# One fp32 convolution unit in place of four, attention heads from the value unit on and five pieces apart, first tap on ScalarE

## What was changed

Three of the four fp32 units become split units, and one (unit 4) stays fp32. The heads are put into the side lane at the end of the last query unit, so that they begin during the value unit, and follow each other by five pieces. The `dt` series runs behind `xbc` unit 6. The first tap of the convolution, with its bias, goes from VectorE's `tensor_scalar` to ScalarE's `activation` (Identity with a scale and a bias); the other three taps run in one phase on VectorE. A condition on the first unit of the second block's convolution names another bank where bank 0 was in use just before.

```diff
-KEYS = 1
-FULL_XBC = (0, 2, 4, 6)
+KEYS = 3
+FULL_XBC = (4,)
...
-HEADS_APART = 4
+HEADS_APART = 5
+DT_BEHIND = 6
...
-            gens=([2, stage("rotary", 0, 3)] if i == 0 else []) + [("rope_q", i, [None] * (0 if i else 2) + ([0, None, 1] if i else [0, None, None, 1]))])
-    add("w_in", 0, 16, 1280, "U1", "ev_v", 0, nc=288, more=6656, nat=True, mode="nat",
-        gens=[8] + [attn1_stage(t, KEYS + HEADS_APART * t) for t in range(8)] + [1, stage("cums", 0, 2)])
+            gens=([2, stage("rotary", 0, 3)] if i == 0 else [10] if i == 3 else []) + [("rope_q", i, [None] * (0 if i else 2) + ([0, None, 1] if i else [0, None, None, 1]))] + ([attn1_stage(t, KEYS + HEADS_APART * t) for t in range(8)] + [1, stage("cums", 0, 2)] if i == 3 else []))
+    add("w_in", 0, 16, 1280, "U1", "ev_v", 0, nc=288, more=6656, nat=True, mode="nat")
...
-            gens2=([3] if i == 0 else []) + [stage("conv4", i, 5)] + ([stage("dt", 0, 6)] if i == 0 else [1] if i == 11 else []))
+            gens2=([3] if i == 0 else []) + [stage("conv4", i, 5)] + ([stage("dt", 0, 6)] if i == DT_BEHIND else [1] if i == 11 else []))
...
-                u.banks[gb % len(u.banks)] in front or u.ev == "ev_ca" and u.i == 0 and gb % 3 != 1):
+                u.banks[gb % len(u.banks)] in front or u.ev == "ev_ca" and u.i == 0 and gb % 3 != (0 if 0 in front else 1)):
...
# ScalarE, conv4
+            if ph == 0:
+                e.wait_ge(evx_d.sem, i + 1)
+                if i:
+                    e.wait_ge(c4_d.sem, c4_d.at(i - 1, "tc"))
+                for m in range(2):
+                    c = 2 * i + m
+                    af(TA[:, m, :], Z[i % 2][:, m, 27:27 + T], ACT.Identity, scale=vec("cw", 4 * c),
+                       bias=vec("cb", c)).then_inc(c4_a.sem)
...
# VectorE, conv4
-            if ph == 0:
-                if i:
-                    e.wait_ge(c4_d.sem, c4_d.at(i - 1, "tc"))
-                e.wait_ge(evx_d.sem, i + 1)
-            for k in (2 * ph, 2 * ph + 1):
+            if ph != 1:
+                return
+            for k in (1, 2, 3):
                 for m in range(2):
                     c = 2 * i + m
                     x = z[:, m, 27 + k:27 + k + T]
-                    if k == 0:
-                        ts(TA[:, m, :], x, vec("cw", 4 * c), vec("cb", c), MUL, ADD).then_inc(c4_d.sem)
+                    if k == 1:
+                        e.wait_ge(c4_a.sem, c4_a.at(i, f"k0m{m}"))
                     else:
                         e.wait_ge(c4_d.sem, c4_d.at(i, f"k{k - 1}m{m}"))
-                        stt(TA[:, m, :], x, vec("cw", 4 * c + k), TA[:, m, :], MUL, ADD).then_inc(c4_d.sem)
+                    stt(TA[:, m, :], x, vec("cw", 4 * c + k), TA[:, m, :], MUL, ADD).then_inc(c4_d.sem)
```

More of the change, by code:

```diff
@@ L693, in hybrid_block_kernel @@
     evx_d = steps("ev_xbc")
-    c4_d = steps("conv4_d", *[f"k{k}m{m}" for k in range(4) for m in range(2)], "tc")
-    c4_a = steps("conv4_a", "th", "out")
+    c4_d = steps("conv4_d", *[f"k{k}m{m}" for k in (1, 2, 3) for m in range(2)], "tc")
+    c4_a = steps("conv4_a", "k0m0", "k0m1", "th", "out")
     ssd_pe = steps("ssd_pe", *[x for s in SSD_PE for x in ({"xt": ["xt", "bc"]}.get(s, [s]))])
@@ L1532, in conv4 @@
         def conv4(i, ph):
-            if ph == 2:
+            if ph == 0:
[6 more added lines that the diff above has]
+                       bias=vec("cb", c)).then_inc(c4_a.sem)
+            elif ph == 2:
                 e.wait_ge(c4_d.sem, c4_d.at(i, "k3m1"))
@@ L2166, in conv4 @@
             z = Z[i % 2]
-            if ph > 1:
-                if ph == 3:
-                    e.wait_ge(c4_a.sem, c4_a.at(i, "th"))
-                    if i:
-                        e.wait_ge(c4_a.sem, c4_a.at(i - 1, "out"))
-                    stt(TC[:, :, :], TB[:, :, :], 1.0, TA[:, :, :], ADD, MUL).then_inc(c4_d.sem)
-                return
-            if ph == 0:
-                if i:
-                    e.wait_ge(c4_d.sem, c4_d.at(i - 1, "tc"))
-                e.wait_ge(evx_d.sem, i + 1)
-            for k in (2 * ph, 2 * ph + 1):
+            if ph == 3:
+                e.wait_ge(c4_a.sem, c4_a.at(i, "th"))
+                if i:
+                    e.wait_ge(c4_a.sem, c4_a.at(i - 1, "out"))
+                stt(TC[:, :, :], TB[:, :, :], 1.0, TA[:, :, :], ADD, MUL).then_inc(c4_d.sem)
+            if ph != 1:
+                return
+            for k in (1, 2, 3):
                 for m in range(2):
```

## The computation

```python
u = rmsnorm(h, g_mix[i])
proj = u @ w_in[i]
q, k, v, z, xbc, dt_raw, g_a, g_s = jnp.split(proj, offsets, axis=-1)
...
attn = sliding_window_sink_attention(q, k, v, sinks[i]).astype(x.dtype)
...
xbc = jax.nn.silu(causal_depthwise_conv(xbc, conv_w[i], conv_b[i])).astype(f32)   # 4 taps
xs, bm, cm = jnp.split(xbc, [D_INNER, D_INNER + SSM_GROUPS * D_STATE], axis=-1)
dt = jax.nn.softplus(dt_raw.astype(f32) + dt_bias[i].astype(f32))
a_neg = -jnp.exp(a_log[i].astype(f32))
y = ssd_chunked(xh, dt, a_neg, bm, cm)
```

## The kernel as it stood

| | |
|---|---|
| median time (lowest, highest) | 2728.64 us (2727.75, 2732.67) |
| the profiled execution: time, span | 2729.7 us, 2727.9 us |
| busy, TensorE matmul / VectorE / ScalarE | 2703.3 / 1961.0 / 1412.5 us |
| chain that ended last | TensorE 96% |
| granted TensorE clock | 0.997 of full speed |

### Profiler output for the unedited kernel

How to read it: one execution, slowest core, us unless ns; L and a number is a source line. 1 busy time by engine, 2 the same in 40 slices (tenths; PEclk the granted TensorE clock), 3 DMA queues, 4 the chain that set the end, 5 groups by cost and what they waited for, 6 DMA issues and landing times.

```text
span 2727.9 us, 41656 instructions
## 1 busy us (share of the span) xinstructions
PE 2703.3 (99%) x16606; PEld 2376.5 (87%) x16606; DVE 1961.0 (72%) x2946; ACT 1412.5 (52%) x2092; POOL 105.6 (4%) x197
## 2 busy tenths in 40 slices
PE   8999999999999999999999999999999999999998
PEld 7888888888888888888888899998888888888887
DVE  8668778667777766677766779877787775677764
ACT  6455556544555554455544552257565553455543
POOL 1320000000000000000000000000000000000000
PEclk9999999999999999999999999999999999999999
DMA  7566556655578888878866557973455555555554
GB/s 248 172 202 204 183 176 208 187 186 186 188 239 281 287 279 300 292 278 278 278 201 214 177 188 240 310 256 109 140 192 189 193 193 188 189 186 185 189 193 143
DMA packets 168914, 581.58 MB, mean 213 GB/s; under 512 B 20128, under 2 KB 26992, under 8 KB 168208
## 3 DMA queue, kind: packets, MB, share of 16 engines
q1 hardware_dynamic: 152368, 526.06, 58.0%
q0 software_dynamic: 16208, 52.85, 5.3%
q10 hardware_dynamic: 144, 0.01, 0.0%
HBM read 535.06 MB, written 43.09 MB: 212 GB/s over the span
## 4 chain that ended last, share of the span: by engine, by line
PE 96%; DMA 1%; DVE 1%; ACT 1%; SPq 0%; issue 0%; DVEq 0%; ACTq 0%
PE PS L973 95%; DMA raw<-in_w_in 1%; PE PS L1313 0%; DVE wl L1940 0%; DVE H L1940 0%; PE PS L1140 0%; DMA raw<-in_w_down 0%; ACT wh L1398 0%; PE PS L1181 0%; SPq L815 0%; PE PS L1371 0%; DVE CC L1940 0%; ACT Z L1398 0%; ACT SX2a L1398 0%; ACT TB L1398 0%
## 5 line engine op out<-in xcount | busy, mean ns | idle before, releaser
L1940 DVE TENSOR_TENSOR wl<-raw,wh 128x1024 fp32r<-128x1024 f32 (+3 forms) x888 | 1039.2, 1195 | 438.1 <-ACT wh L1398 436.1
L1398 ACT ACTIVATE wh<-raw 128x1024 fp32r<-128x1024 f32 (+3 forms) x888 | 894.7, 1031 | 525.3 <-PE PS L973 399.3
L973 PE MATMUL PS<-CHt,wh 128*128 128x512 f32 x2816 | 885.9, 395 | 0.0
L973 PE MATMUL PS<-BIGt,wh 128*128 128x512 f32 (+1 forms) x2816 | 755.9, 356 | 0.9 <-issue 0.6
L973 PE MATMUL PS<-AHt,wh 128*128 128x512 f32 (+1 forms) x2080 | 635.7, 386 | 10.2 <-DVE wl L1940 10.1
L973 PEld LDWEIGHTS PS<-CHt,wl 128*128 128x128 f32 x2816 | 529.0, 188 | 124.8
L973 PE MATMUL PS<-CHt,wl 128*128 128x256 f32 x2816 | 553.5, 278 | 0.0
L973 PEld LDWEIGHTS PS<-BIGt,wl 128*128 128x128 f32 x2304 | 435.5, 189 | 79.0 <-issue 0.2
L973 PE MATMUL PS<-BIGt,wl 128*128 128x256 f32 x2304 | 498.4, 279 | 0.0
L973 PEld LDWEIGHTS PS<-BIGt,wh 128*128 128x128 f32 x2816 | 435.1, 190 | 5.3 <-issue 3.8
L973 PEld LDWEIGHTS PS<-AHt,wl 128*128 128x128 f32 x1952 | 367.8, 188 | 80.0 <-issue 0.7
(11 more groups left out here) (311 smaller groups left out, 1634.1 us busy)
## 6 DMA issues: line engine op xcount, KB each, us to landing
raw<-in_w_up SPq DMA_DIRECT2D x264, 512.0 KB, 5.1
raw<-in_w_in SPq DMA_DIRECT2D x196, 512.0 KB, 4.2
raw<-in_w_down SPq DMA_DIRECT2D x132, 512.0 KB, 4.3
raw<-in_w_gate SPq DMA_DIRECT2D x88, 512.0 KB, 5.7
raw<-in_w_down SPq DMA_DIRECT2D x56, 384.0 KB, 3.5
PKR<-in_w_in SPq DMA_DIRECT2D x36, 512.0 KB, 5.3
parked_halves<-PKH POOLq DMA_DIRECT2D x36, 512.0 KB, 5.8
parked_halves<-PKL POOLq DMA_DIRECT2D x36, 512.0 KB, 7.2
```

Of the source, the lines that this page charges most:

```text
L973: return e.matmul(o, l, r, start=start, stop=stop, skip_group_check=True)
L1398: return e.activation(o, x, f, **k)
L1940: return e.tensor_tensor(o, x, y, op)
```

## Timing with the edit

Run time stayed within half a per cent, up by 0.24%.

| | before | after |
|---|---|---|
| median time (lowest, highest), 12 runs each | 2729.0 us (2727.75, 2732.67) | 2735.47 us (2732.52, 2739.71) |
| ratio to before, 95% interval | | 1.0024 [1.0016, 1.0031] |
| the profiled execution: time, span | 2729.7, 2727.9 us | 2735.4, 2733.6 us |
| busy, TensorE matmul / VectorE / ScalarE | 2703.3 / 1961.0 / 1412.5 us | 2699.4 / 1969.1 / 1437.3 us |
| chain that ended last, TensorE's share | 96% | 92% |

The change made the kernel 0.24% slower. TensorE's busy time fell by 3.9 us, so work did leave it, but the span grew by 5.7 us. The runs and windows that answer and the earlier trace rows follow. First TensorE in order of time in the changed kernel (start, us, what): the fp32 unit that stayed still takes 7.0 us a run (139.45 to 146.46 us).

A forecast was written before the change was run, and what follows sets the result against it. The prediction took TensorE to bound the kernel where the change acts. From 2728.6 us it took 8.4 us saved by the unit exchange and added 0.9 us of new waits, giving 2721.1 us, range 2719.4 to 2726.0.

The forecast's parts named there:

- Where the kernel is bound: Where the change acts, TensorE was taken as the limit, busy for all 20.00 us of both windows read.
- The gain of the exchange: On TensorE, three units going from fp32 (14.00 us) to split (11.2 us) were to save 8.4 us.
- The new waits: Added VectorE and ScalarE work, spread over some 170 us of convolution units, was to cost a few tenths to 2 us.
- The first tap: Moving 24 first taps was to take 10.0 us off VectorE and put an estimated 10 to 12 us on ScalarE.
- The strongest way to the other side: Late low parts: TensorE waits about 1 us at each of 12 new pieces, giving 2732 us; slower by over 0.2%: 0.06.

## Looking back

### Why the prediction was wrong

All stretch figures here are for TensorE from the value unit's first matmul to the first one of the attention output projection, 190.56 us before and 195.64 us in the changed kernel, in the profiled executions.

**Where the kernel is bound: right.** TensorE was taken to be the limit between 80 and 260 us, and in the kernel before it is never idle there. Work taken from it does count: with one fp32 unit in place of four and nothing else changed, the kernel took 2725.89 us against 2729.11 us.

**The gain of the exchange: right in kind, sized too large.** Three units at 14.00 us for three at 11.2 us were to save 8.4 us. The fp32 units measured 13.83 us each. The split units took 11.5 us each where the units were changed alone (34.41 us for three more), in part because they are entered again after every group of a head's matmuls: the first 512-column matmul after such a group lasts 0.50 us in the row of the trace against 0.40 us otherwise. The exchange alone gave back 7.1 us; in the changed kernel, less the time lost to the clock, 6.7 us.

**The new waits: the step that failed.** "A few tenths to 2 us" were expected, 0.9 us in the sum, because VectorE and ScalarE had room on average and the heads, five pieces apart, would lie more evenly. In the changed kernel TensorE stood idle for 8.65 us of this stretch, 7.4 us of it for the probabilities of five heads. From 82 to 250 us VectorE was busy for 124.5 of 168 us and ScalarE for 107.5: there was room, but it was not where the heads stood. (The room before was read from two windows of 20 us, as 11.34 to 17.98 us busy for VectorE and 9.33 to 14.18 us for ScalarE; over all nine from 80 to 260 us it is 9.55 to 17.98 and 5.86 to 14.18 us.) ScalarE took up its program in order (the last head's scaling stood ready for 1.53 us behind a convolution's output, a tap and another head's output), and a head is a chain through VectorE, ScalarE and TensorE with one phase to a piece. A convolution unit has four pieces, and the convolution behind it puts its first tap and last output, its other taps, its tanh and its closing product into the first to the fourth of them. Heads five apart drift through all four steps. Three heads whose probabilities fell in the first or third step waited 5.3 us behind taps, a tanh or an output that itself waits for another engine; the two in the fourth step never waited. The other 2.1 us are two heads that waited for late splits with no convolution step ahead of them.

**The main cause, therefore, is where the heads fall, not how much work there is.** With the heads four pieces apart and all else of the change kept, the kernel took 2725.59 us with 0.52 us idle when every head's probabilities fell in the step of the closing product. It took 2734.55 us with 10.35 us idle when the first head began one piece later, in the step of the first tap, and 2728.01 us with 5.30 us idle, 1.93 us of them late low parts, when it began two pieces later, in the step of the other taps. These three have the same work and the same spacing, and neither an earlier nor a later start explains their order; one piece is worth up to 9.0 us. Part by part: putting the heads back into their old places, which is the third of these kernels, took the changed kernel from 2735.47 to 2728.01 us, putting the first tap back took it to 2731.37 us, and putting the four fp32 units back left it at 2734.58 us, 0.9 us lower and not clear of the noise. The exchange of units, with the waits that come with it, thus took 3.2 us off where the heads kept their places and nothing that can be told from noise where they drift. With the four fp32 units the same drifting heads cost only 3.12 us of idle time: the number of splits is not the cause by itself, but with fewer of the long fp32 pieces a head in a bad step has less time to catch up.

**The first tap: a mechanism was missed.** Moving it was priced as busy time, 10.0 us off VectorE and an estimated 10 to 12 us onto ScalarE. ScalarE's row is 589 ns, so 14 us for 24, and busy time was not what hurt. The other three taps became one block of 2.46 us on VectorE, with the tanh on ScalarE behind it. Where the heads drift the move cost 4.1 us, of which 2.0 us lie in the stretch. What it costs with the heads in their old places is not shown: the two kernels to compare, 2728.01 and 2725.89 us, also differ in where the `dt` series runs and in the condition on a bank, and the profile of the first has 1.7 us of half clock behind a wait that is not the tap's.

**The strongest way to the other side was named, with the wrong wait.** It had heads, taps and splits meeting in the same pieces, with late low parts as the result and 2732 us. They met; but low parts, which are made four pieces ahead, were late by 0.2 us in all in the changed kernel, while a head's next phase is due one piece later. The lead is no full protection: with the heads in their old places, low parts were late once, by 1.93 us with the tap moved and by 1.44 us without, since VectorE stood for a DMA of the queries' rotation ahead of them.

**The clock was not in the sum.** After the longest wait (2.68 us, ended at 220.43 us) the granted clock fell to half for some 3.4 us, which costs 1.7 us. The windows of the changed kernel show it (TensorE busy, weight loads, VectorE, ScalarE, GpSimd, clock, DMA, GB/s):

```profile
220.00:222.00 2.00, 1.57 (x10) 1.48 (x11) 0.64 (x1) 2.00 (x3) 0.00 (x0) 0.80 0.52 207
222.00:224.00 2.00, 2.00 (x7) 1.68 (x7) 2.00 (x5) 0.27 (x1) 0.00 (x0) 0.50 0.30 59
224.00:226.00 2.00, 2.00 (x12) 1.75 (x11) 2.00 (x4) 0.88 (x2) 0.00 (x0) 0.84 0.50 203
```

**The sum as it came out**, in this stretch: -41.5 us of fp32 units, +34.7 us of split units, +1.7 us of clock, +1.5 us of heads and value unit, +8.65 us of waits, 5.1 us in all; the profiled span grew by 5.7 us and the median by 6.5 us. The rest, 0.6 us of the profiled span, was not traced to a line. What also stays open is how the heads' own matmuls came to take 1.3 us more; a group of transposes takes 0.88 us behind a wait where it takes 0.82 without one, and with the heads four apart in the step of the closing product all of them took 19.53 us against 19.66 before. That kernel's stretch is 6.9 us shorter than before and its profiled span 6.2 us, near what the exchange was to give; its median is only 3.3 us lower, as the profiled execution was the fastest of ten, and why the others are slower is open.

### What to carry to other kernels

When chains of short steps are spread over units of a fixed number of pieces, make their spacing a multiple of that number and choose the step in which they fall; an "even" spacing that has no common factor with the unit visits every step, the bad ones too. Room on average says nothing about a chain with one piece of lead: read what stands ahead of it in each engine's program, step by step. Before a tap or a copy is moved to another engine for balance, look at which block it leaves behind on the first and whose wait it brings to the second.

### What the runs showed of the hardware that was not expected

A single short wait of TensorE can cost a spell at half clock, 1.2 GHz, on top. The granted clock in 2-us windows fell to 0.50 after one wait of 2.68 us in the changed kernel. It did so after one of 1.84 us with the first tap put back on VectorE, of 2.83 us with the four fp32 units put back, of 1.93 us with the heads put back, and of 2.36 us with the heads four apart in the step of the first tap. TensorE had worked without a wait for 6.6 us or more ahead of each. But waits as long passed without a spell: 1.86 us in the changed kernel (ended at 184.19 us), 2.38 us in the last of those named (at 173.19 us), and 2.04 us with the heads four apart in the step of the closing product (at 257.44 us), with 16.9, 39 and 50 us of work ahead. So the length of the wait alone does not decide, and what does is open. The kernel before, the one with one fp32 unit alone, and the one with the heads four apart in the step of the closing product show no such spell in this stretch.

A plain fp32 unit bears interruptions by the heads' fp32 matmuls better than a split unit: the four of the kernel before took 13.83 us each, less the heads' own time, the first with one group of a head's matmuls inside and the others with two, while split units took 11.5 us where the two uninterrupted pairs at 50 us had promised 11.2.
